# Column chunks of 384, 384 and 320 in place of 364, 364 and 360 in a hybrid encoder step

## What was changed

The three column chunks get new bounds: columns 0 to 383, 384 to 767 and 768 to 1087, in place of 0 to 363, 364 to 727 and 728 to 1087. Number and order of the matmuls stay, as do the banks. All reads of those banks follow: the helper `pieces`, the reads that multiply a bank by the row norm `rB`, and the two column parts in which the last value tile of a ConvFFN is finished. Two lists in the kernel before, for the last unit of the odd input projection and for the last down-projection (`LAST_CHUNKS`, `Y_CHUNKS`), have these bounds already and stay as they are.

```diff
-CHUNKS = [(0, 364), (364, 364), (728, 360)]
+CHUNKS = [(0, 384), (384, 384), (768, 320)]
...
             a = CHUNKS[2][0]
-            return [(PS[:, 3 * s:3 * s + 2, 0:364], t[:, off:off + a].rearrange("p (c n) -> p c n", c=2)),
-                    (PS[:, 3 * s + 2, 0:360], t[:, off + a:off + R])]
+            return [(PS[:, 3 * s:3 * s + 2, 0:384], t[:, off:off + a].rearrange("p (c n) -> p c n", c=2)),
+                    (PS[:, 3 * s + 2, 0:320], t[:, off + a:off + R])]
...
-        PARTS = ((slice(0, 728), slice(0, 724)), (slice(728, EXT - 2), slice(724, R)))
+        PARTS = ((slice(0, 768), slice(0, 764)), (slice(768, EXT - 2), slice(764, R)))
...
-                    tt(e[:, 2:730].rearrange("p (c n) -> p c n", c=2), PS[:, 3 * ps:3 * ps + 2, 0:364],
-                       rB[:, 0:728].rearrange("p (c n) -> p c n", c=2), ALU.mult)
-                    tt(e[:, 730:2 + SEQ], PS[:, 3 * ps + 2, 0:SEQ - 728], rB[:, 728:SEQ], ALU.mult)
-                    tt(e[:, 4 + SEQ:EXT], PS[:, 3 * ps + 2, SEQ - 728:360], rB[:, SEQ:R], ALU.mult) \
+                    tt(e[:, 2:770].rearrange("p (c n) -> p c n", c=2), PS[:, 3 * ps:3 * ps + 2, 0:384],
+                       rB[:, 0:768].rearrange("p (c n) -> p c n", c=2), ALU.mult)
+                    tt(e[:, 770:2 + SEQ], PS[:, 3 * ps + 2, 0:SEQ - 768], rB[:, 768:SEQ], ALU.mult)
+                    tt(e[:, 4 + SEQ:EXT], PS[:, 3 * ps + 2, SEQ - 768:320], rB[:, SEQ:R], ALU.mult) \
                         .then_inc(S(f"{t}_{'gv'[s]}ext"), 1)
...
```

More of the change, by code:

```diff
@@ L1403, in _ @@
                 else:
-                    tt(uT[:, g, HIST:HIST + 728].rearrange("p (c n) -> p c n", c=2), PS[:, 3 * s:3 * s + 2, 0:364],
-                       rB[:, 0:728].rearrange("p (c n) -> p c n", c=2), ALU.mult)
-                    tt(uT[:, g, HIST + 728:HIST + SEQ], PS[:, 3 * s + 2, 0:SEQ - 728], rB[:, 728:SEQ], ALU.mult)
-                    last = tt(uT[:, g, U_S:UEXT], PS[:, 3 * s + 2, SEQ - 728:360], rB[:, SEQ:R], ALU.mult)
+                    tt(uT[:, g, HIST:HIST + 768].rearrange("p (c n) -> p c n", c=2), PS[:, 3 * s:3 * s + 2, 0:384],
+                       rB[:, 0:768].rearrange("p (c n) -> p c n", c=2), ALU.mult)
+                    tt(uT[:, g, HIST + 768:HIST + SEQ], PS[:, 3 * s + 2, 0:SEQ - 768], rB[:, 768:SEQ], ALU.mult)
+                    last = tt(uT[:, g, U_S:UEXT], PS[:, 3 * s + 2, SEQ - 768:320], rB[:, SEQ:R], ALU.mult)
                 last.then_inc(S("in_ev"), 1)
@@ L1627, in last_extend @@
                                               par[:, 3 * l + 2, :].rearrange("p (i t) -> p i t", i=2)[:, :, 2 * FT - 1:2 * FT])
-                        tt(e[:, 2:730].rearrange("p (c n) -> p c n", c=2), PS[:, 3:5, 0:364],
-                           rB[:, 0:728].rearrange("p (c n) -> p c n", c=2), ALU.mult).then_inc(S(f"{t}_aext"), 1)
-                    else:
-                        tt(e[:, 730:2 + SEQ], PS[:, 5, 0:SEQ - 728], rB[:, 728:SEQ], ALU.mult)
-                        tt(e[:, 4 + SEQ:EXT], PS[:, 5, SEQ - 728:360], rB[:, SEQ:R], ALU.mult).then_inc(S(f"{t}_vext"), 1)
+                        tt(e[:, 2:770].rearrange("p (c n) -> p c n", c=2), PS[:, 3:5, 0:384],
+                           rB[:, 0:768].rearrange("p (c n) -> p c n", c=2), ALU.mult).then_inc(S(f"{t}_aext"), 1)
+                    else:
+                        tt(e[:, 770:2 + SEQ], PS[:, 5, 0:SEQ - 768], rB[:, 768:SEQ], ALU.mult)
+                        tt(e[:, 4 + SEQ:EXT], PS[:, 5, SEQ - 768:320], rB[:, SEQ:R], ALU.mult).then_inc(S(f"{t}_vext"), 1)
                 def last_taps(part):
```

## The computation

```python
z = h @ w_in                                   # input projection of a mixer
out = jnp.concatenate([a, p], axis=-1) @ w_out # output projection
...
up = x @ w_up                                  # ConvFFN, 1024 -> 2 * 2816
ext = jnp.concatenate([hist, up], axis=1)
c = conv_b + ext[:, 0:S] * conv_w[0]
for j in range(1, CONV_W):
    c = c + ext[:, j:j + S] * conv_w[j]
gate, val = jnp.split(c, 2, axis=-1)
return (jax.nn.silu(gate) * val) @ w_down, ext[:, -(CONV_W - 1):]
```

## Where the time went without the edit

| | |
|---|---|
| time, median of 3 runs | 2418.57 us (2410.65 to 2421.39) |
| the profiled execution: time, span | 2410.84 us, 2408.9 us |
| mean granted TensorE clock in it | 0.991 |
| TensorE matmuls, busy | 2353.9 us, 98% of the span |
| TensorE weight loads, busy | 2275.2 us, 94% |
| VectorE, ScalarE, GpSimd busy | 57%, 33%, 9% |
| share of TensorE in the chain that ended last | 93% |
| share of the helper's line 240 in it | 80% |

### Profiler output for the unedited kernel

One profiled execution on the slowest core, in us unless ns is written; L12 is line 12 of the kernel. 1 busy time (PEld: TensorE's weight loads), 2 busy tenths in 40 slices (PEclk: granted clock), 3 DMA queues, 4 the chain that ended last, 5 costly groups with the idle time before them and its releaser, 6 DMA issues.

```text
span 2408.9 us, 36427 instructions
## 1 busy us (share of the span) xinstructions
PE 2353.9 (98%) x15001; PEld 2275.2 (94%) x15001; DVE 1374.5 (57%) x1943; ACT 805.2 (33%) x1432; POOL 219.1 (9%) x145
## 2 busy tenths in 40 slices
PE   8998898999999999999999999999999999999998
PEld 7998677999999999999999977999999999999997
DVE  4444665655555555555565677436555555555557
ACT  5333666432222222222235587223222222222224
POOL 3445001000000000000012044000000000000003
PEclk9999899999999999999999999999999999999999
DMA  5112100211111111111102110121111111111102
GB/s 158 54 51 69 41 14 10 70 53 53 52 35 36 51 35 52 52 42 45 35 1 67 29 31 2 53 70 53 53 35 52 52 35 50 37 35 52 53 1 76
DMA packets 108803, 111.13 MB, mean 46 GB/s; under 512 B 3449, under 2 KB 98720, under 8 KB 108717
## 3 DMA queue, kind: packets, MB, share of 16 engines
q1 hardware_dynamic: 103780, 107.47, 14.0%
q10 hardware_dynamic: 4936, 2.47, 0.4%
HBM read 99.98 MB, written 9.42 MB: 45 GB/s over the span
## 4 chain that ended last, share of the span: by engine, by line
PE 93%; DVE 3%; ACT 2%; issue 1%; POOL 1%; DMA 0%; ACTq 0%; DVEq 0%; POOLq 0%
PE PS L240 80%; PE PS L375 2%; PE PS L2049 2%; PE PS L2471 1%; PE PS L2083 1%; PE PS L2408 1%; PE PS L2067 1%; PE PS L2302 1%; PE PS L2427 1%; PE PS L2251 1%; PE PS L1970 1%; PE PS L2503 0%; PE PS L1952 0%; DVE nm L1465 0%; PE PS L302 0%
## 5 line engine op out<-in xcount | busy, mean ns | idle before, releaser
L240 PE MATMUL PS<-xhi,uphi_f 128*128 128x364 f32 x2064 | 678.7, 329 | 0.5 <-issue 0.5
L240 PE MATMUL PS<-xhi,uplo_f 128*128 128x364 f32 x2064 | 676.3, 328 | 0.0
L240 PE MATMUL PS<-xlo,uphi_f 128*128 128x364 f32 x2064 | 673.9, 327 | 0.0
L240 PEld LDWEIGHTS PS<-xhi,uphi_f 128*128 128x128 f32 x2064 | 388.2, 188 | 1.2 <-issue 0.7
L240 PEld LDWEIGHTS PS<-xlo,uphi_f 128*128 128x128 f32 x2064 | 387.5, 188 | 0.5
L240 PEld LDWEIGHTS PS<-xhi,uplo_f 128*128 128x128 f32 x2064 | 387.5, 188 | 0.0
L240 PE MATMUL PS<-hhi_f,dhi_f 128*128 128x364 f32 (+1 forms) x1008 | 331.4, 329 | 2.2 <-DVE hlo_f L1343 2.2
L240 PE MATMUL PS<-hhi_f,dlo_f 128*128 128x364 f32 (+1 forms) x1008 | 330.7, 328 | 0.0
L240 PE MATMUL PS<-hlo_f,dhi_f 128*128 128x364 f32 (+1 forms) x1008 | 329.5, 327 | 0.0
L1672 DVE TENSOR_TENSOR resid<-PS,resid 128x728 f32<-128x728 f32 x320 | 216.7, 719 | 177.3 <-PE PS L240 177.3
L240 PE MATMUL PS<-xhi,whi 128*128 128x364 f32 (+1 forms) x792 | 263.2, 332 | 0.4 <-DVE wlo L1343 0.4
(11 more groups left out here) (335 smaller groups left out, 3266.1 us busy)
## 6 DMA issues: line engine op xcount, KB each, us to landing
graw<-in_w_up SPq DMA_DIRECT2D x22, 1024.0 KB, 5.0
vraw<-in_w_up SPq DMA_DIRECT2D x22, 1024.0 KB, 5.0
draw<-in_w_down SPq DMA_DIRECT2D x22, 1024.0 KB, 4.8
wraw<-in_w_in_even SPq DMA_DIRECT2D x16, 512.0 KB, 3.8
wraw<-in_w_in_odd SPq DMA_DIRECT2D x10, 512.0 KB, 4.2
out_y_prompt<-yN SPq DMA_DIRECT2D x8, 512.0 KB, 2.8
xnat<-in_x_prompt SPq DMA_DIRECT2D x3, 1024.0 KB, 6.4
op_raws<-in_w_out_odd SPq DMA_DIRECT2D x12, 256.0 KB, 2.9
```

The lines of the kernel that those rows point to most:

```text
L240: last = nc.tensor.matmul(PS[:, 3 * s + c, 0:width], w, x[:, a:a + width], start=(k == 0 and n == 0), stop=(k == nk - 1 and n == 2))
```

## Measured

Run time stayed within half a per cent, up by 0.42%.

The changed kernel takes 2424.0 us (median of 9 runs, 2422.05 to 2426.91) against 2411.55 us of before in the same rounds: ratio 1.0042, 95% interval 1.0028 to 1.0056. It is slower by about 0.4%. The profiled execution has a span of 2422.2 us, 13.3 us more than before, at a granted clock of 0.993 (0.991 before).

A forecast was written before the change was run, and what follows sets the result against it. The prediction took TensorE to bound the kernel where the change acts: 1288 groups of nine matmuls x 6.9 ns = 8.9 us, and 2418.6 - 8.9 = 2409.7 us. It predicted 2409 us, range 2398 to 2420.

The forecast's parts named there:

- the long stretch: Products helper on the chain of waits: 4410 matmuls back to back in 728.70 us, 1487.1 ns for nine, no wait ending there.
- TensorE bounds the kernel there, and nothing else counts: Where the change acts, TensorE was to set the time; for VectorE's reads of PSUM nothing was counted.
- the longer first piece that VectorE reads: Down projection: piece longer by 40 of 728 columns frees banks later; 160 tiles at 40 ns, 6.4 us, 2425 us; slower: 0.05.
- nine at the new widths cost 1480 ns: Products helper, per k tile and output tile: 3 x (2 x 173.3 + 146.8) = 1480.2 ns, 6.9 ns less than before.
- the 6.9 ns: Products helper: saving claimed for each nine matmuls, 1480.2 ns in place of 1487.1, over 1288 such groups.
- the change of bank: Rival in the products helper: three bank changes per nine matmuls cost the 6.9 ns; time stays at 2418 us; no own chance.
- 8.9 us less: Three large users of the products helper: 1288 groups of nine matmuls x 6.9 ns, nearly all on the path setting the end.

## Afterwards

### Why the prediction was wrong

**What the change does to the time.** It makes the kernel slower by 0.42% (ratio 1.0042, interval 1.0028 to 1.0056), because nine matmuls of a k tile now take 1499.9 ns in place of 1487.1 where TensorE runs without a gap. Main cause: two widths, six matmuls at 384 and three at 320, take turns in every k tile, and this costs 20 ns for nine. In the long stretch the six at 384 take 1068 ns from start to start, where single-width steps give 1040, and the three at 320 take 432 in place of 440. Put at the end of the kernel, with no other engine computing, this nine takes 1500 ns too, in one bank at one offset as well as in three banks; from single-width steps it would be 2 x 520 + 440 = 1480.

**That TensorE bounds the kernel there, and nothing else counts: right.** The prediction saw one dense stretch of 4410 matmuls. It went from 728.70 to 734.97 us, twice, which with a smaller piece (101.29 to 102.20 us) makes up the 13.3 us by which the profiled spans differ. TensorE waits for nothing in it, so the longer first piece that VectorE reads, named as the strongest way to a slower kernel, plays no part. Slower came another way, which the prediction didn't have.

**That nine at the new widths cost 1480 ns: the step that failed.** The prediction took the steps of 384 and 320 from places where one width runs alone (173.3 and 146.8 ns) and added them up. Those two figures hold, also after the change. What failed is adding them: the time of a mixed sequence is not the sum of the steps of its widths. The prediction then charged the 6.9 ns by which the old nine lies above 1480 to the old widths, or to the change of bank. But a straight line through its two steps gives 165.0 ns at 364 columns and 163.3 at 360, so 1480 for the old nine as well; its rows held no sign that the old widths cost more, and mixing was not among the causes it weighed. With the same new widths but each chunk run through all k tiles before the next, the kernel took 2411.39 us, back at the time before. With the old widths this order made it slower, 2418.54 us, since the old mixture is cheaper (1487 ns for nine) than its widths one after the other (1495).

**That the 6.9 ns of before over 1480 may be the price of changing bank: wrong.** Three equal widths in three banks take 31.20 us for 180 matmuls, as in one bank. Alone, 364 columns cost 166.7 ns and 360 164.5, where the line through 320 and 384 gives 165.0 and 163.3. So the old widths are indeed slower in themselves, 1494 ns for nine by these steps, and their mixture takes half of that back.

**Size.** Predicted were 8.9 us less, measured are about 12.5 us more (2424.0 against 2411.55). The price of this mixture is 20 ns for nine, three times the 6.9 ns that were to be saved. That the predicted 2409 us lies only 15 us from the measured time is in part luck: it was counted from 2418.6 us, the median of three runs, and nine runs of the kernel before gave 2411.55. The gain was there for other widths: 368, 368 and 352 give 1480 ns and 2404.22 us, ratio 0.9962 (0.9949 to 0.9976).

**What stays open.** Why the steps settle as they do. Shown is that it depends on the sequence of widths and on the columns of the weight tiles (1500, 1473 and 1467 ns with 128, 64 and 32), and not on bank, offset or on which tiles are read. Not shown is whether the narrower weight load or the smaller write to PSUM that goes with it makes that difference. The Trainium skill, TensorE: Matmul & The Clock Gate, section Back-to-back issue gap, says that in a stream of weight loads and matmuls both set the spacing. At 320 columns the runs with narrower weights agree (146.7 ns with 128 weight columns, 143.3 with 32), at 384 the step stays at 173.3.

### What to carry to other kernels

In a dense stream of matmuls that each load weights, measure the sequence as it will run, not its widths one by one; a block of 180 matmuls at the end of the kernel gave the time for nine in the kernel to within 1 ns for the three cuts that ran in both. The first such block came out 12 ns too long, since it holds the start, so put another before it. Choose chunk widths by such a block: of the cuts of 1088 columns tried, 384, 384, 320 took 1500 ns, 364, 364, 360 1487 and 368, 368, 352 1480, and no rule of distance or of multiples of 16 told them apart. Nine further cuts, measured in blocks alone, took 1480 to 1496 ns, and 512, 512, 64 about 1708. A long run of one width isn't always better: it took the price away from 384, 384, 320 (2424.0 to 2411.39 us) and made 364, 364, 360 slower (2411.24 to 2418.54 us).

### What the runs showed of the hardware that was not expected

- After a rise from 320 to 384 columns some six matmuls pass before the steps are back at 173.3 ns (175, 178, 185, 176, 182, 173 ns), and after the drop two go faster than 146.7 (145, 140). A round costs 20 ns with 6 and 6 or 12 and 12 in a row, and 3.5 with 3 and 3.
- A mixture can cost less than its widths alone: 364, 364, 360 take 1487 ns in turns and 1495 in the kernel in runs of one width.
- Two widths 16 columns apart cost nothing at 336 and 320, and 26 ns in six at 400 and 384, though 400 and 384 alone lie on the same line (180.1 and 173.3 ns).
- With weight tiles of 128 columns, and w columns throughout, a matmul steps by w / 2.4 + 13.3 ns at 320, 384, 400 and 512 (226.9 ns), but by about 3 ns more at 448, 480 and 496 (202.8, 216.7 and 223.3 ns). The Trainium skill, TensorE: Matmul & The Clock Gate, section Back-to-back issue gap, has w / 2.4 + 2.5 ns for a lone gap; here, with a weight load before every matmul, the larger figure was measured.
